# Hybrid encoder layer on eight cores: the filters' sum of squares taken by TensorE instead of GpSimd

## The diff under test

The two f32 sums on GpSimd go away. TensorE takes each pair's bf16 squares, two steps after its products, as the moving operand of two products with a 128x2 selector in bf16, whose one column of ones picks the order; 64 such products accumulate in one PSUM bank. GpSimd keeps its place in the order of the pairs by waiting for the filter products. The two f32 products of the old sums are gone, and what waited for them waits for the 32nd sum.

```diff
-        sel2 = es.enter_context(nc.sbuf_tensor("sel2", [128, 2, 2], F32))
+        sel2 = es.enter_context(nc.sbuf_tensor("sel2", [128, 2, 2], BF16))
...
             wait_stores(sp, stA_st, 32)
             sp.wait_ge(f_hp, 64)
-            sp.wait_ge(f_nm, 1)
+            sp.wait_ge(f_ss, 32)
...
-            for o in range(2):
-                pl.memset(fsum[o], 0.0).then_inc(f_ss, 1)
...
             for w in range(32):
-                pl.wait_ge(f_sq, w + 1)
-                for d in range(2):
-                    pl.wait_ge(f_ss, 2 * w + d + 2 if w or d else 2)
-                    pl.tensor_tensor(out=fsum[w % 2], in0=fsum[w % 2], in1=sqr[w % 2][:, d * 512:(d + 1) * 512], op=ALU.add
-                                     ).then_inc(f_ss, 1)
+                pl.wait_ge(f_hp, 2 * w + 2)
...
-            def filter_norm():
-                pe.wait_ge(f_ss, 66)
-                for o in range(2):
-                    m = pe.matmul(PS[0:2, 4, :], sel2[:, o, :], fsum[o], start=(o == 0), stop=(o == 1))
-                m.then_inc(f_nm, 1)
+            def filter_sum(w):
+                pe.wait_ge(f_sq, w + 1)
+                for d in range(2):
+                    m = pe.matmul(PS[0:2, 4, :], sel2[:, w % 2, :], sqr[w % 2][:, d * 512:(d + 1) * 512],
+                                  start=(w + d == 0), stop=(w + d == 32))
+                m.then_inc(f_ss, 1)
...
-                    if w == 35:
-                        filter_norm()
+                    if 2 <= w < 34:
+                        filter_sum(w - 2)
...
             def filter_square(w):
                 ac.wait_ge(f_h, 2 * w + 2)
-                wait_past(ac, f_ss, 2 * w if w >= 2 else 0)
+                wait_past(ac, f_ss, w - 1)
```

More of the change, by code:

```diff
@@ L176, in build_program @@
         fE = ring(84, 2, [128, 512], F32)
-        fsum = [view(o * KB, [128, 512], F32) for o in (196, 200)]
         stA = ring(180, 3, [128, 1024], BF16)
@@ L245, in build_program @@
             sem, ("f_wa", "f_wm", "f_wp", "f_p1", "f_p2", "f_a", "f_sin", "f_e", "f_q", "f_hs"))
-        f_hp, f_E, f_h, f_sq, f_ss, f_nm, f_A, f_Ae, f_sd, f_nr, f_sk, f_nc, f_cs = map(
-            sem, ("f_hp", "f_E", "f_h", "f_sq", "f_ss", "f_nm", "f_A", "f_Ae", "f_sd", "f_nr", "f_sk", "f_nc", "f_cs"))
+        f_hp, f_E, f_h, f_sq, f_ss, f_A, f_Ae, f_sd, f_nr, f_sk, f_nc, f_cs = map(
+            sem, ("f_hp", "f_E", "f_h", "f_sq", "f_ss", "f_A", "f_Ae", "f_sd", "f_nr", "f_sk", "f_nc", "f_cs"))
         stA_st = sems("stA_st", 3)
@@ L508, in gpsimd_program @@
                     convert_ff1(w // 3 - 5, w // 3 - 4)
-            pl.wait_ge(f_nm, 1)
+            pl.wait_ge(f_ss, 32)
             pl.dma_start(out=wsT, in_=wsT_d).then_inc(gate_ld, 16)
@@ L1054, in filters_and_first_projection @@
                     if w == 39:
-                        ac.wait_ge(f_nm, 1)
+                        ac.wait_ge(f_ss, 32)
                         act(sdRow, PS[0:2, 4, :], AF.Sqrt, 1.0, epsT[0:2, 0:1]).then_inc(f_sd, 1)
```

## What the kernel has to compute

```python
def hyena_filters(L, w1, b1, f1, w2, b2, f2, w3):
    ...
    h = (h @ w3.astype(f32)).reshape(L, HYENA_ORDER, N_DIRS, B_WIDTH)
    ...
    h = h * (decay + DECAY_SHIFT)
    return h * lax.rsqrt(jnp.sum(h * h, axis=(0, 2), keepdims=True) + EPS)
```

## The kernel as it stood

| what | value |
|---|---|
| three runs of the kernel | 1222.09, 1245.11, 1372.11 us (median 1245.11) |
| the profiled execution: its own time, its span | 1222.95 us, 1221.3 us |
| spans of the eight cores | 1205.1 to 1221.3 us |
| busy share of the span | PE 90%, ACT 48%, DVE 41%, POOL 12% |
| GpSimd's additions (line 497) | 64, 88.3 us busy, 1380 ns each, from 39.4 to 153.3 us |
| the chain that ended last, by engine | PE 70%, DVE 8%, issue 7%, ACT 7%, DMA 6%, POOL 2% |

### Its profile

One profiled execution on the slowest core, in us unless ns is written; L12 is line 12 of the kernel. 1 busy time (PEld: TensorE's weight loads), 2 busy tenths in 40 slices (PEclk: granted clock), 3 DMA queues, 4 the chain that ended last, 5 costly groups with the idle time before them and its releaser, 6 DMA issues.

```text
span 1221.3 us, 17005 instructions; the slowest of 8 cores (1205.1 to 1221.3 us)
## 1 busy us (share of the span) xinstructions
PE 1093.3 (90%) x5380; PEld 483.9 (40%) x5380; DVE 503.6 (41%) x669; ACT 589.9 (48%) x865; POOL 148.0 (12%) x135
## 2 busy tenths in 40 slices
PE   2588998899775999888999999999999999999997
PEld 0233444433232333443444444444444444444443
DVE  5798544657542767633344376520200110010011
ACT  3987755667643555331222267771165046206600
POOL 3599710000000001011001000000000000000000
PEclk9899998989997999999999999999999999999999
DMA  8359656667475666499747265661153134224301
GB/s 253 122 114 206 132 167 121 147 142 174 116 205 171 155 187 130 144 182 149 125 58 90 49 242 195 219 227 68 69 190 121 69 106 170 86 86 154 107 18 52
DMA packets 110713, 168.38 MB, mean 138 GB/s; under 512 B 23098, under 2 KB 72734, under 8 KB 109348
## 3 DMA queue, kind: packets, MB, share of 16 engines
q1 hardware_dynamic: 62276, 132.43, 32.8%
q0 software_dynamic: 48352, 34.87, 21.0%
HBM read 158.10 MB, written 54.53 MB: 174 GB/s over the span
## 4 chain that ended last, share of the span: by engine, by line
PE 70%; DVE 8%; issue 7%; ACT 7%; DMA 6%; POOL 2%; DVEq 0%; SPq 0%; ACTq 0%; POOLq 0%
PE ps L922 18%; PE ps L907 17%; PE ps L870 4%; PE ps L654 4%; PE ps L874 4%; DVE arena L1227 4%; PE ps L885 3%; DMA arena<-w_in 2%; PE ps L860 2%; PE ps L864 2%; DMA arena<-bd 2%; PE ps L777 2%; PE ps L778 2%; DVE arena L1224 2%; POOL arena L497 2%
## 5 line engine op out<-in xcount | busy, mean ns | idle before, releaser
L907 PE MATMUL ps<-arena 128*128 128x512 bf16 x1024 | 225.4, 379 | 3.1 <-ACT arena L1177 1.9
L922 PE MATMUL ps<-arena 128*128 128x512 bf16 x1024 | 221.7, 379 | 0.0
L1224 DVE TENSOR_TENSOR arena<-ps,arena 128x1024 bf16<-128x1024 f32 (+2 forms) x144 | 132.8, 927 | 171.2 <-ACT arena L951 110.2
L951 ACT ACTIVATE arena<-ps 128x512 bf16<-128x512 f32 (+2 forms) x208 | 131.0, 630 | 147.7 <-PE ps L870 95.7
L1236 DVE RECIPROCAL stats<-stats 128x1 f32<-128x1 f32 (+1 forms) x50 | 8.1, 162 | 389.6 <-ACT stats L951 389.6
L922 PEld LDWEIGHTS ps<-arena 128*128 128x128 bf16 x1024 | 100.2, 98 | 120.8
L907 PEld LDWEIGHTS ps<-arena 128*128 128x128 bf16 x1024 | 99.4, 98 | 122.0 <-issue 4.9
L954 ACT ACTIVATE tabj<-ps 128x1024 bf16<-128x1024 f32 x32 | 32.8, 1024 | 210.5 <-PE ps L922 198.1
L951 ACT ACTIVATE ps<-ps 128x512 f32<-128x512 f32 x128 | 74.7, 583 | 47.8 <-PE ps L907 47.4
L497 POOL TENSOR_TENSOR arena<-arena 128x512 f32<-128x512 f32 x64 | 88.3, 1380 | 30.6 <-ACT arena L951 23.5
L1083 ACT COPY arena<-ps 128x1024 f32<-128x1024 f32 x64 | 64.8, 1013 | 51.3 <-PE ps L730 49.4
(11 more groups left out here) (151 smaller groups left out, 1305.8 us busy)
## 6 DMA issues: line engine op xcount, KB each, us to landing
arena<-wff_bf_scratch SPq DMA_DIRECT2D x64, 512.0 KB, 3.4
arena<-x SPq DMA_DIRECT2D x32, 512.0 KB, 12.4
dk<-arena SPq DMA_DIRECT2D x32, 256.0 KB, 3.1
wff_bf_scratch<-w_ff POOLq DMA_DIRECT2D x16, 512.0 KB, 7.8
arena<-dk SPq DMA_DIRECT2D x32, 256.0 KB, 6.3
dz<-arena SPq DMA_DIRECT2D x32, 256.0 KB, 3.1
arena<-dz SPq DMA_DIRECT2D x32, 256.0 KB, 4.2
bd<-arena SPq DMA_DIRECT2D x32, 256.0 KB, 2.9
```

The source lines that it names most:

```text
L907: m = pe.matmul(psb(ff1_bank(tb, f)), w1b[n % 3][:, k, (f % 2) * 128:(f % 2) * 128 + 128], hnT[:, k, tb * 512:(tb + 1) * 512], start=(k == ...
L922: m = pe.matmul(psb(2 * s + half), fT[:, f, q * 128:(q + 1) * 128], wff2[:, f, half * 512:(half + 1) * 512], start=(f == 0), stop=(f == 31))
L951: return ac.activation(out=o, in_=in_, func=func, bias=bias, scale=scale)
L1224: return ve.tensor_tensor(out=o, in0=a, in1=b, op=op)
```

## Forecast, written ahead of the run

It took ScalarE (50 to 80 us), VectorE and GpSimd (80 to 110) and TensorE (125 to 140) as nearly full. -4 - 2 - 1.8 + 3.5 = -4.3 us from 1222.95 gave 1219 us, range 1209 to 1240.

## Timing with the edit

Run time stayed within half a per cent, up by 0.41%.

The changed kernel took 1230.5 us (median) against 1224.1 us for the kernel before on the same chips. The ratio is 1.0041, 95% interval 1.0024 to 1.0059: slower by 5 us, small but clear of the noise. The profiled execution took 1230.5 us, with a span of 1228.8 us on its slowest core; the other cores span 1208.7 to 1226.1 us.

The account below looks back on a forecast made before the run.

Parts of the forecast that it names:

- -4 - 2 - 1.8 + 3.5: Filter stage, 39 to 155 us: ScalarE's waits, quieter GpSimd, f32 norm and last 16 products sum to -4.3 us.
- -4 us of ScalarE's waits: Filter pairs: of 11.7 us ScalarE waited for GpSimd's additions, 4 us gained; nearly full VectorE would absorb most.
- -2 us by a quieter GpSimd: Filter pairs: additions probably share a resource with VectorE; removing them may give VectorE 2 us.
- 48 of the 64 added products put into gaps of TensorE at no cost: Before 118 us: some 48 of the 64 added products, 0.216 us each, fall into TensorE's gaps.
- The last 16 products cost 3.5 us where TensorE is full: After 118 us: the last 16 added products fall where TensorE is full and add 3.5 us.
- -1.8 us for the f32 norm: Norm of x: removing the two-product f32 norm takes 1.81 us off the chain.
- Their wait for the squares adds nothing: Added products, once running: TensorE already waits each step for a later eviction of the same ScalarE queue; cost nothing.
- The way to a slower kernel that it named: Filter pairs: wait ties TensorE to ScalarE's squares, next pair's products behind; nearly 10 of 13.8 us paid, 1231 us.

## Review

### Why the prediction was wrong

The prediction was 1219 us, 4.3 us faster; the kernel became 0.41% slower, 5 us. The time lies inside the range of 1209 to 1240 us, on the wrong side. The main cause of the outcome is a collision of transfers that the prediction had no term for. Freed of its additions, GpSimd issued the 2 MB table of the convolution (FT) 16.8 us after the first load of w_in in place of 20.4 us, so that the last load of w_in landed 4.1 to 7.6 us after the table's issue, by core, in place of 0.9 to 4.8 us. On the slowest core a store of the filters took 13.7 us to land, ScalarE, whose output ring holds three of them, stood idle for 6.6 us, and TensorE behind it for 4.3 us. With the table's load alone moved behind the filters, the changed kernel took 1.0004 (0.9981 to 1.0027) times the time of the kernel before, in place of 1.0041; the same move in the kernel before gave 1.0006.

- **The sum "-4 - 2 - 1.8 + 3.5" put the transfers that GpSimd issues at nothing, and that is the first step that failed.** Moving the table's load brought pair 24 of the filters from 122.5 to 117.9 us: 4.6 us.
- **"-4 us of ScalarE's waits and -2 us by a quieter GpSimd", with 48 of the 64 added products put into gaps of TensorE at no cost, is the second.** Without the collision the three together are worth 2.7 us at pair 24 (117.9 us with the table moved, against 120.6 us before), less than half of the 6 us put down; with it they are a loss of 1.9 us. Both reliefs came: ScalarE's waits for GpSimd (11.9 us, from 82 to 121 us on one core) are gone, and VectorE's scaling of x fell from 1628 to 1278 ns, 16 times, 5.6 us less busy time. But the gaps of TensorE had been there because the other engines held it up. With the table moved TensorE is busy 44.26 of the 45 us from 80 to 125 us, where it was busy 37.63 us before, and the added products are 13 to 14% of the chain there, about 6 us. They became part of the new limit. With the products cut to 8 columns the steps to pairs 18 to 21 fell from 3.2 to 3.0 us. How much of the 2.7 us is owed to the waits for GpSimd, and how much to VectorE, no run separates.
- **"The last 16 products cost 3.5 us where TensorE is full" held.** Pairs 24 to 31 take 30.6 us in place of 27.2 us: 3.4 us over seven pairs, 0.49 us per pair. On the chain the two products of a pair take 0.52 us, a little more than two times the 0.216 us of a product in the undisturbed stretches.
- **"-1.8 us for the f32 norm" was counted too high.** From the last transform to the first loop the stage takes 83.1 us in place of 84.0 us: 0.9 us.
- **"Their wait for the squares adds nothing" was not contradicted.** With the table moved, pairs 10 to 24 take 47.2 us (before 50.3 us) with all those waits in place, and in no trace of the changed kernel was idle time of TensorE ahead of such a product ended by a square. What the order costs by itself was not tried.
- **The way to a slower kernel that it named, the products on the path throughout, came in part only, and its 1231 us lies beside the measured median of 1230.5 us by luck.** It had the kernel slower without any stall, with nearly 10 us paid for the products; with the table moved the kernel is 1.0004 times the kernel before. With GpSimd held back three pairs, cutting nearly all products to 8 columns moved pair 24 by 0.4 us (123.2 to 122.8 us) and the first loop by 4.1 us.

The sum as measured, at the first loop: -2.7 (faster pairs up to 24) + 4.6 (the collision) + 3.4 (products, pairs 24 to 31) + 0.4 (up to the last transform) - 0.9 (norm and what lies behind it) = +4.8 us. Of the 9.1 us between the forecast and this sum, 4.6 are the collision, 3.3 the smaller gain up to pair 24, 0.9 the norm and 0.3 the late products. The main error was to treat GpSimd as an adder only. It is also the engine that starts the loads, and its additions had spaced them.

What stays open is how the 4.6 us divide. That the table's load makes the stall is shown; that its closeness to w_in does is supported, not isolated. With the table two pairs later most of the 4.6 us came back (pair 24 at 118.5 us), but both distances grew, from w_in to the table (16.8 to 23.8 us) and from the table to the first w_ff conversion (10.1 to 12.9 us). In the kernel before with its loads three pairs earlier the second distance was 9.8 us, shorter than in the changed kernel, and no store took over 10.5 us; that speaks against w_ff alone. In the changed kernel with GpSimd three pairs behind, one core had the last w_in load landed 2.9 us after the table's issue, no later than the kernel before had on some cores, and a store still took 13.9 us; that speaks against w_in alone. The faster pairs, which want the ring's buffers back sooner, are the third candidate.

### What to carry to other kernels

When work is taken off an engine that also issues transfers, list what it issues and work out the new start times and their distances, not only its busy time. Put such loads behind a condition that means "the DMA engines are free" instead of a place in a loop whose pace may change: here the end of the stage served (1.0004 in place of 1.0041); waiting for the load before to land was not tried. An exchange of free work for work on the full engine is paid in the stretch where that engine is full: here 0.49 us per pair. And a gap that another engine's delay has made closes when the change takes the delay away, so work that is to fill it must be priced against the new limit.

### What the runs showed of the hardware that was not expected

GpSimd's additions slowed some of VectorE's work and left other work alone. The form that reads two large operands from SBUF went from 1628 to 1278 ns; the form that reads one of them from PSUM stayed (679 and 681 ns), as did the copy from PSUM. From 50 to 125 us on the slowest core of each kernel (count, busy us and mean ns; then idle time before), before:

```profile
L1227 DVE SCALAR_TENSOR_TENSOR arena<-arena,ps 128x512 bf16<-128x512 f32 x42 | 26.9, 679 | 10.9 <-ACT arena L951 8.2 <-PE ps L602 2.5
L1227 DVE SCALAR_TENSOR_TENSOR arena<-arena,stats 128x1024 bf16<-128x1024 f32 x16 | 26.1, 1628 | 0.3 <-PE ps L574 0.2
```

And after:

```profile
L1221 DVE SCALAR_TENSOR_TENSOR arena<-arena,ps 128x512 bf16<-128x512 f32 x40 | 25.7, 681 | 19.5 <-ACT arena L945 17.6 <-PE ps L595 1.8
L1221 DVE SCALAR_TENSOR_TENSOR arena<-arena,stats 128x1024 bf16<-128x1024 f32 x16 | 20.4, 1278 | 0.3 <-DVE stats L1230 0.2
```

The Trainium skill, "GPSIMD Engine Reference", section "1. Specifications", states that GpSimd's SBUF interfaces are shared with VectorE and lists instructions with two SBUF inputs among those that contend; these two pairs of rows agree.

The stall also cost clock. In the changed kernel TensorE had stood idle 4.28 us ahead of its first product behind the stall on core 2, and the products then started 0.38 to 0.43 us apart, about twice the 0.216 us of the undisturbed stretches; that is the 1.2 GHz level in place of 2.4 GHz. From 98 to 112 us the granted clock was 0.76 to 0.88 on five of the eight cores, and 1.00 on the other three. The rows of core 2:

```profile
103.27 0.58 PE L611 MATMUL ps<-arena,tabj 128*128 128x512 bf16 x1 [4.28 <-ACT arena L995]
103.65 0.63 PE L612 MATMUL ps<-arena,tabj 128*128 128x512 bf16 x1
104.08 0.63 PE L613 MATMUL ps<-arena,tabj 128*128 128x512 bf16 x1
```
